# Layer norms in two VectorE operations, with gain and shift taken inside and no part for GpSimd

**Profile.** The page is one execution under the profiler, slowest core; times in us unless marked ns, Lnnn a source line. Parts: engine busy times, 40 slices in busy tenths (PEclk is TensorE's granted clock), DMA queues, the critical chain, the costliest instruction groups (busy, mean ns, idle before and its releaser), DMA issues.

```text
span 1256.5 us, 22236 instructions; the slowest of 8 cores (1229.8 to 1256.5 us)
## 1 busy us (share of the span) xinstructions
PE 1068.3 (85%) x6982; PEld 538.9 (43%) x6982; DVE 524.5 (42%) x1169; ACT 387.7 (31%) x615; POOL 533.4 (42%) x632
## 2 busy tenths in 40 slices
PE   2989889998589999986344899989998999889995
PEld 0455345443345555554222444434444444445342
DVE  0234234444658888887422005620464026700122
ACT  0313222231126767766312331123212321123000
POOL 2044343321015676586315571237423752246332
PEclk9989889999589999997567899999999999989998
DMA  9985969992156578655886792239422962057001
GB/s 161 164 120 78 137 125 174 209 188 70 49 142 152 151 151 188 168 142 135 175 233 159 120 154 63 84 84 151 94 68 87 152 114 84 34 94 126 1 34 51
DMA packets 83296, 152.83 MB, mean 122 GB/s; under 512 B 10508, under 2 KB 37896, under 8 KB 82160
## 3 DMA queue, kind: packets, MB, share of 16 engines
q0 software_dynamic: 27584, 74.27, 37.6%
q1 hardware_dynamic: 53288, 68.74, 19.4%
q10 hardware_dynamic: 2312, 8.41, 1.7%
HBM read 189.98 MB, written 35.66 MB: 180 GB/s over the span
## 4 chain that ended last, share of the span: by engine, by line
PE 69%; DMA 10%; DVE 6%; POOL 6%; issue 5%; ACT 3%; POOLq 1%; SPq 0%; DVEq 0%; ACTq 0%
PE pp L1741 18%; PE pp L1716 16%; PE pp L592 15%; PE pp L568 5%; DMA arenaX<-w_in 4%; PE pp L1689 4%; PE pp L1300 2%; DMA arenaZ<-ln2b 2%; DMA arenaY<-xgrp 1%; PE pp L1730 1%; POOL arenaY L1976 1%; DMA arenaX<-xpair 1%; DMA arenaY<-FSC 1%; ACT arenaX L1377 1%; PE pp L619 1%
## 5 line engine op out<-in xcount | busy, mean ns | idle before, releaser
L592 PE MATMUL pp<-arenaX,arenaY 128*128 128x512 bf16 (+2 forms) x1080 | 243.8, 369 | 4.5 <-DVE arenaY L747 2.3
L1716 PE MATMUL pp<-arenaY 128*128 128x512 bf16 x1024 | 234.5, 388 | 9.9 <-ACT arenaY L1796 9.2
L1741 PE MATMUL pp<-arenaX,arenaY 128*128 128x512 bf16 x1024 | 223.1, 379 | 0.0
L1976 POOL TENSOR_TENSOR arenaY<-arenaY 128x512 bf16<-128x512 f32 x128 | 132.5, 1035 | 130.1 <-ACT arenaY L1813 129.2
L1716 PEld LDWEIGHTS pp<-arenaY 128*128 128x128 bf16 x1024 | 99.2, 99 | 128.9 <-issue 20.6
L1741 PEld LDWEIGHTS pp<-arenaX,arenaY 128*128 128x128 bf16 x1024 | 99.7, 98 | 118.4 <-issue 0.4
L848 POOL TENSOR_TENSOR arenaY<-arenaY 128x256 bf16<-128x256 f32 (+4 forms) x76 | 47.0, 619 | 241.5 <-DVE arenaY L762 240.5
L592 PEld LDWEIGHTS pp<-arenaX,arenaY 128*128 128x128 bf16 x1080 | 96.7, 98 | 115.9 <-issue 23.8
L1377 ACT ACTIVATE arenaX<-pp,negm 128x1024 bf16<-128x1024 f32 x96 | 106.9, 1114 | 95.3 <-PE pp L1300 82.8
L1813 ACT ACTIVATE arenaY<-pp 128x512 f32<-128x512 f32 x128 | 76.4, 597 | 163.8 <-PE pp L1716 122.3
L568 PE MATMUL pp<-arenaY,arenaX 128*128 128x512 bf16 x384 | 95.7, 402 | 28.3 <-DMA arenaX<-w_in 24.1
(11 more groups left out here) (208 smaller groups left out, 1373.2 us busy)
## 6 DMA issues: line engine op xcount, KB each, us to landing
arenaY<-w_up POOLq DMA_DIRECT2D x64, 512.0 KB, 5.5
arenaX<-VV SPq DMA_DIRECT2D x69, 130.0 KB, 4.1
arenaY<-xgrp POOLq DMA_DIRECT2D x8, 1024.0 KB, 15.6
arenaX<-w_down POOLq DMA_DIRECT2D x8, 1024.0 KB, 9.5
arenaX<-w_in POOLq DMA_DIRECT2D x7, 1024.0 KB, 27.7
arenaX<-xpair POOLq DMA_DIRECT2D x13, 512.0 KB, 12.2
arenaZ<-xo SPq DMA_DIRECT2D x10, 512.0 KB, 4.2
y_p<-arenaZ ACTq DMA_DIRECT2D x10, 512.0 KB, 2.7
```

The lines of the kernel that those rows point to most:

```text
L592: ins = e.matmul(out[:, c0:512], lhsT=x_t[:, c, :], rhs=wj[j][:, c, c0:512], start=c == 0, stop=c == 7)
L1716: ins = e.matmul(ps[use % 4], lhsT=wup[rk % 4][:, k % 2, c, :], rhs=x1T[:, c, :], start=c == 0, stop=c == 7)
L1741: ins = e.matmul(ps[use % 4], lhsT=hT[:, c, t * 128:(t + 1) * 128], rhs=wdn[:, c, half * 512:(half + 1) * 512], start=c == 0, stop=c == 31)
L1976: e.tensor_tensor(out=hT[:, k, :], in0=relu_t[hk % 2], in1=relu_t[hk % 2], op=ALU.mult).then_inc(s_hT, 1)
```

**Timings so far.**

- time, median of 3 runs: 1264.22 us (1258.24 to 1381.41)
- the profiled execution: 1258.08 us, span 1256.5 us on the slowest core
- spans of the 8 cores: 1229.8 to 1256.5 us
- PE busy in the span: 1068.3 us (85%)
- DVE busy: 524.5 us (42%)
- ACT busy: 387.7 us (31%)
- POOL busy: 533.4 us (42%)
- chain that ended last: PE 69%, DMA 10%, DVE 6%, POOL 6%, issue 5%, ACT 3%

**Task.**

```
def layernorm(x, g, b):
    xf = x.astype(F32)
    mu = xf.mean(-1, keepdims=True)
    var = jnp.square(xf - mu).mean(-1, keepdims=True)
    return ((xf - mu) * lax.rsqrt(var + LN_EPS) * g.astype(F32) + b.astype(F32)).astype(x.dtype)

def layer_output(x, o_att, y_ret, w_out, ln1_g, ln1_b, w_up, w_down, ln2_g, ln2_b):
    heads = jnp.concatenate([o_att.reshape(B, T, W_ATT), y_ret], axis=-1).astype(x.dtype)
    mix = jnp.einsum('bte,ed->btd', heads, w_out)
    x1 = layernorm(ALPHA * x + mix, ln1_g, ln1_b)
    h = jnp.square(jax.nn.relu(jnp.einsum('btd,df->btf', x1, w_up)))
    ffn = jnp.einsum('btf,fd->btd', h, w_down)
    return layernorm(ALPHA * x1 + ffn, ln2_g, ln2_b)
```

**Patch.** The normalization (x - mean) * rstd * gain + shift is regrouped as ((x - mean) * gain) * rstd + shift: two VectorE operations over 1024 columns, of which the first needs only the mean. The GpSimd multiplications and additions go, as do the two extra VectorE ones of the later tiles and the small operation that made -mean * rstd. The four gain and shift arrays come from the host with their row repeated 128 times, and are loaded as plain 128 x 1024 tiles. VectorE now waits for them before the norm of tile 0. GpSimd issues the same four weight loads, each after the first norm of a tile of 0 to 3, as before.

```diff
-    ln1g = din("ln1g", [1, 1024])
+    ln1g = din("ln1g", [128, 1024]).ap()
...
-            e.dma_start(out=dst, in_=bass.AP(src, 0, [[0, 128], [1, 1024]])).then_inc(s_lnp, 16)
+            e.dma_start(out=dst, in_=src).then_inc(s_lnp, 16)
...
-        def layer_norm(which, q):
-
-            src = yacc[q % 7]
+        def layer_norm(which, q, rows=128):
+
+            y = yacc[q % 7][0:rows, :]
+            gain, shift = (ln1g_sb, ln1b_sb) if which == 1 else (ln2g_sb, ln2b_sb)
+            own.up(e.scalar_tensor_tensor(out=y, in0=y, scalar=stats[0:rows, 12:13], in1=gain[0:rows, :],
+                                          op0=ALU.subtract, op1=ALU.mult))
             e.wait_ge(s_sd, ln_no[which, q] + 1)
             own.up(e.reciprocal(out=stats[:, 14:15], in_=stats[:, 14:15]))
             own.hold(e)
-            own.up(e.scalar_tensor_tensor(out=stats[:, 15:16], in0=stats[:, 12:13], scalar=-1.0, in1=stats[:, 14:15],
-                                          op0=ALU.mult, op1=ALU.mult))
-            own.hold(e)
-            return e.tensor_scalar(out=src, in0=src, scalar1=stats[:, 14:15], scalar2=stats[:, 15:16], op0=ALU.mult, op1=ALU.add)
+            return e.scalar_tensor_tensor(out=y, in0=y, scalar=stats[0:rows, 14:15], in1=shift[0:rows, :],
+                                          op0=ALU.mult, op1=ALU.add)
...
-            if q < 4:
-                layer_norm(1, q).then_inc(s_ln0, 1)
-            else:
-                own.up(layer_norm(1, q))
+            if q == 0:
+                e.wait_ge(s_lnp, 64)
+            layer_norm(1, q).then_inc(s_ln, 1)
             if q + 2 == SMP:
                 group_norm()
-            if q >= 4:
-                if q == 4:
-                    e.wait_ge(s_ln, 4)
-                own.hold(e)
-                own.up(e.tensor_tensor(out=yacc[q % 7], in0=yacc[q % 7], in1=ln1g_sb, op=ALU.mult))
-                own.hold(e)
-                e.tensor_tensor(out=yacc[q % 7], in0=yacc[q % 7], in1=ln1b_sb, op=ALU.add).then_inc(s_ln, 1)
...
-            layer_norm(2, q).then_inc(s_nrm, 1)
+            layer_norm(2, q).then_inc(s_aff, 1)
...
-        def affine(q):
-            e.wait_ge(s_nrm, finished(q))
-            own.up(e.tensor_tensor(out=yacc[q % 7], in0=yacc[q % 7], in1=ln2g_sb, op=ALU.mult))
-            own.hold(e)
-            e.tensor_tensor(out=yacc[q % 7], in0=yacc[q % 7], in1=ln2b_sb, op=ALU.add).then_inc(s_aff, 1)
-
-        def affine1(q):
-            if q == 0:
-                e.wait_ge(s_lnp, 64)
-            e.wait_ge(s_ln0, q + 1)
-            own.up(e.tensor_tensor(out=yacc[q % 7], in0=yacc[q % 7], in1=ln1g_sb, op=ALU.mult))
-            own.hold(e)
-            e.tensor_tensor(out=yacc[q % 7], in0=yacc[q % 7], in1=ln1b_sb, op=ALU.add).then_inc(s_ln, 1)
...
         for q in range(4):
-            affine1(q)
+            e.wait_ge(s_ln, q + 1)
             load_down(e, 4 + q)
         for rd in range(16):
             if rd % 4 == 0:
                 up(rd // 4)
-            if rd == 13:
-                affine(SMP)
-            if rd:
-                affine(rd - 1)
             for a in brought(rd):
                 if a + 2 == SMP:
                     gate()
-        affine(15)
```

More of the change, by code:

```diff
@@ L173, in build @@
     w_out = din("w_out", [1024, 1024]).ap()
-    ln1g = din("ln1g", [1, 1024])
-    ln1b = din("ln1b", [1, 1024])
+    ln1g = din("ln1g", [128, 1024]).ap()
+    ln1b = din("ln1b", [128, 1024]).ap()
     w_up = din("w_up", [16, 128, 2048]).ap()
     w_down = din("w_down", [8, 128, 4096]).ap()
-    ln2g = din("ln2g", [1, 1024])
-    ln2b = din("ln2b", [1, 1024])
+    ln2g = din("ln2g", [128, 1024]).ap()
+    ln2b = din("ln2b", [128, 1024]).ap()
     c_ident = din("c_ident", [128, 128]).ap()
@@ L1577, in build @@
     s_ln = sem("ln1_done")
-    s_ln0 = sem("ln1_normed")
     s_x1b = sem("x1_bf16")
@@ L1591, in build @@
     s_yads = sem("sample_y_added")
-    s_nrm = sem("y_normed")
     s_aff = sem("y_affine")
@@ L1932, in ln2_sample @@
             layer_stats(SMP)
-            layer_norm(2, SMP).then_inc(s_nrm, 1)
+            layer_norm(2, SMP).then_inc(s_aff, 1)
         def ln2(q):
@@ L2179 @@
         m["w_out"] = f(w_out)[0]
-        m["ln1g"] = f(ln1_g)
-        m["ln1b"] = f(ln1_b)
+        m["ln1g"] = np.broadcast_to(f(ln1_g).reshape(1, 1024), (128, 1024))
+        m["ln1b"] = np.broadcast_to(f(ln1_b).reshape(1, 1024), (128, 1024))
         m["w_up"] = f(w_up)[0].reshape(8, 128, 16, 2, 128).transpose(2, 1, 3, 0, 4).reshape(16, 128, 2048)
         m["w_down"] = f(w_down)[0].reshape(8, 4, 128, 1024).transpose(0, 2, 1, 3).reshape(8, 128, 4096)
-        m["ln2g"] = f(ln2_g)
-        m["ln2b"] = f(ln2_b)
+        m["ln2g"] = np.broadcast_to(f(ln2_g).reshape(1, 1024), (128, 1024))
+        m["ln2b"] = np.broadcast_to(f(ln2_b).reshape(1, 1024), (128, 1024))
         m.update(_constants(c))
```

**Estimate beforehand.** TensorE was taken to bound most of the output part, with norms on the path only at its start (11 us) and end (4 us). The sum of 15 us gave 1249 from 1264.2, stated as 1248; range 1236 to 1259 us.

**Outcome.** The edit saved 1.6% of the run time.

The changed kernel takes 1241.38 us (median of 4 runs, 1234.06 to 1245.22), the kernel before 1262.28 us beside it. The ratio is 0.9837 with a 95% interval of 0.9814 to 0.9860, which at 1262.28 us is 20.6 us less (17.7 to 23.5). The profiled execution has spans of 1211.6 to 1243.6 us on the eight cores, against 1229.8 to 1256.5 us before.

A forecast was written before the change was run, and what follows sets the result against it.

The forecast's parts named there:

- the start: Start of the output part, arrays' landing to up projection: last norm ends near 680 instead of 691.5, 11 us gained.
- the end: End of the program: two 1.23 us operations after the last statistics end near 1246.8 instead of 1250.7, 4 us gained.
- the loads: Gain and shift arrays: landing taken as unchanged; 5 to 10 of 24 us might go if repeated-row reading was slow.
- the middle: Output part beside the down projection: TensorE is the bound, so the 15 or so middle norms should give nothing.
- about 7 us a tile: First four tiles, before the up projection: about 7 us for each tile in turn, where it was 9.9.
- the step that took the end of the norm for the end of the chain: Program end: the last norm's earlier end, near 1246.8 instead of 1250.7, was counted as 4 us of kernel time.
- The cost of the new operation: VectorE in the norms: a new full-width operation costs about what an old 128x1024 addition cost, 1.23 us.

**Why the prediction held the time but not its terms.**

The forecast was 1248 us with a range of 1236 to 1259; measured were 1241.38. The measured ratio lies within 2%, to which the forecast gave 0.84. The forecast named both places on the path, the start and the end, each with the right sign. Its sum was 15 us, and the output part became 20.7 us shorter: 12.9 instead of 11 in the start, 6.7 instead of 4 at the end, 2.0 instead of nothing in the loads, and 0.8 lost in the middle instead of nothing.

**The main cause.** Before the first up projection four tiles must be normed one after the other, and the old norm passed each through GpSimd twice, at 2.35 us a pass. With the change, the stretch from the landing of the gain and shift arrays to the up projection fell from 38.5 to 25.6 us (mean of the cores), 12.9 of the 20.7 us. With only the first norms of these four tiles put back to the old form it was 38.6 us again, and the kernel took 1254.27 us against 1264.63 us for the kernel before beside it. With every norm in the old grouping of three operations, but all of them on VectorE, it was 30.9 us: 7.6 us come from GpSimd's part, and 5.3 from two operations in place of three.

Why GpSimd's passes over one tile did not run beside VectorE's work on the next, the rows of the kernel before show. ScalarE takes the square root of a tile only after it has cast the tile ahead to bf16 and copied it out transposed, and that cast waits for GpSimd's addition. The statistics of tile 3 were done at 680.4 us. ScalarE cast tile 2 from 681.5 us and took tile 3's square root only at 684.8, and VectorE went on at 685.1 (start us, us; the idle time of the engine before it is in brackets):

```profile
680.24 0.15 DVE L1884 TENSOR_SCALAR stats<-stats 128x1 f32<-128x1 f32 x1
681.50 1.06 ACT L1788 ACTIVATE arenaZ<-arenaZ 128x1024 bf16<-128x1024 f32 x1 [6.58 <-POOL arenaZ L1995]
684.84 0.19 ACT L1782 ACTIVATE stats<-stats 128x1 f32<-128x1 f32 x1
685.13 0.16 DVE L1890 RECIPROCAL stats<-stats 128x1 f32<-128x1 f32 x1 [4.74 <-ACT stats L1782]
```

On that core VectorE waited 16.7 us in all for square roots in the start; with the change it waited for none there. Whether the square root taken ahead of the cast would have given a part of the gain with GpSimd left in the norms was not tried.

The forecast was 11 us, from about 7 us a tile. With the change the last of the four norms ended 18.9 us after the first on the slowest core, in steps of 5.8, 7.2 and 5.8 us, so 6.3 us a tile; in the long step VectorE waited 1.3 us for TensorE's mix. The step was right and its size a little small.

**The end.** The forecast said 4 us for the last norm. That much it was: from the last tile's first statistics to the end of its norm 8.6 us before and 4.5 after. What failed is the step that took the end of the norm for the end of the chain. GpSimd's DRAIN, the synchronization instruction that each engine has on the last line of the program, ended 5.6 us after its last operation, and 2.6 us after the last store had landed. With the change GpSimd's last operation ends at 1163.8 us, 80 us before the program, so the DRAIN is hidden, and the end fell by 6.7 us (14.4 to 7.8). One memset of 0.11 us on GpSimd behind the last norm, in the changed kernel, made the end 2.9 us longer.

**The loads.** The prediction took their landing as unchanged, since as many bytes are written, and named 5 to 10 us as possible if the repeated reading of one row were slow. They landed 2.0 us earlier; with the row form put back alone they landed 2.3 us later than with the repeated rows. The direction agrees in both, with a spread of the cores as large as the difference, so what made the loads faster stays open.

**The middle.** Forecast: nothing, though VectorE does two full-width operations of 1.28 us for each norm where it did one of 0.81 us in a second norm. Measured: 0.8 us more of 545, within the 2 to 3 us by which the cores of one kernel differ there. TensorE waited for VectorE once in the middle, 1.5 us before and 1.8 after. That the margin is not endless was shown by the norms in three operations, all on VectorE: the middle took 3.5 us more than with two. Of it 1.8 are this one wait, in which the mix of tile 16 waits for VectorE (3.6 us instead of 1.8). The rest fits a granted clock of 0.979 over the middle instead of 0.982.

**The cost of the new operation.** Taken at 1.23 us from the old additions over two tensors, it was 1.275 and 1.285 us. The old normalizing operation, with one tensor operand, took 0.81 us. The Trainium skill, "VectorE: DVE Perf Modes", section "Mode 2×_2P — use both read ports for one tensor", says that an fp32 operation with one tensor gets two results a cycle and one with two tensors only one. The three durations agree with it in kind: folding the gain into the first operation makes that operation slower by 0.47 us and saves one of 1.23 us. What two operations saved in this kernel is shown by the norms in three operations, all on VectorE: that kernel took 1249.63 us, 13.2 us less than the kernel before (7.6 to 18.6), and its output part is 10.5 us longer than with two. About half of the gain is thus the regrouping, which also lets the first full-width operation run beside ScalarE's square root (for the last tile it started at 1237.65 us and ran 1.28 us, while the root was taken from 1237.83 to 1238.03). The other 10.2 us are GpSimd out of the norms, with 2.0 us of loads that land earlier among them.

**GpSimd against VectorE.** The same addition over 128x1024 numbers took 2.35 us on GpSimd and 1.23 us on VectorE, 1.9 times as long. By the Trainium skill, "GPSIMD Engine Reference", section "3.1 Elementwise — side-by-side cycle accounting", it is 1.96 times at 2048 columns; the trace agrees.

**What to carry to other kernels.**

Divide a helper engine's work into that which stands in a serial stretch (a start before the main engine can run, the last tile) and that beside a busy TensorE: here 100 us of GpSimd work went and 20.7 us came back, none of it from the middle. In the serial stretch look also at the order in which a third engine takes its work: it can keep one tile's passes from running beside the next tile's. Where an affine follows a normalization, fold gain and shift each into an operation that is there anyway, and put the part that needs no variance ahead of the wait for it. At the end of a program look at when each engine's closing DRAIN ends, not only at the last store, and give GpSimd its last work early.

**What was not expected of the hardware.**

The DRAIN of GpSimd on the last line of the program ended 5.6 to 5.7 us after its last operation, on every core of every kernel here, after three kinds of last operation: after a full-width addition (recorded with 7987 ns, 2.3 of them beside the addition), after the squares of the sample tile (6941 ns, 1.3 of them beside two operations) and after a memset of 0.11 us (5597 ns). Those of SyncE took 7 ns and those of ScalarE 123 to 158 ns, and VectorE's ended 0.05 us after its last operation. What it consists of was not tried.
